# First eight weight slots multiplied unsplit with the whole h, a ring of eight for the modulation's tiles, decay sums four places later

## What was changed

The first eight weight slots (`EARLY`, six before) are not split any more: TensorE multiplies the landed weights with `xT`, both as plain float32, one matmul where three passes stood. Their landing places are freed by TensorE's use of the slot. They leave `stop` open, as the accumulations go on with split slots. The splits ahead of h blocks 8 to 15 on ScalarE, VectorE and GpSimd are gone; slots nine and ten are split among these blocks, where slots seven and eight were. The ring of the modulation has eight places instead of six. The decay itself (`gate_decay`) keeps its place on VectorE; its sums (`cumulate`) and what follows them come four places later on every engine.

```diff
-ADA_RING = 6
+ADA_RING = 8
-EARLY, EARLY_MORE = 6, 8
+EARLY, EARLY_MORE = 8, 10
...
-SPLIT = [slot[0] != "gate" and not (slot[0] == "out" and slot[2] in WHOLE) for slot in SLOTS]
+SPLIT = [n >= EARLY and slot[0] != "gate" and not (slot[0] == "out" and slot[2] in WHOLE) for n, slot in enumerate(SLOTS)]
...
-        PLACES.append(8 if at > WINDOW_END else 4)
+        PLACES.append(8 if at > WINDOW_END else 6 if at < EARLY else 4)
...
# ScalarE
-            steps += [..., (g0 + 18, gate_sums), (g0 + 20, gate_last)]
+            steps += [..., (g0 + 22, gate_sums), (g0 + 24, gate_last)]
...
             mod_row(3)
-            for n in range(EARLY):
-                split_hi(act, n)
...
# VectorE
-            steps += [(g0 + 12, gate_in), (g0 + 14, gate_beta), (g0 + 15, gate_decay), (g0 + 19, gate_rest), (g0 + 22, gates_there)]
+            steps += [(g0 + 12, gate_in), (g0 + 14, gate_beta), (g0 + 15, gate_decay), (g0 + 23, gate_rest), (g0 + 26, gates_there)]
...
             mod_row(3)
-            for n in range(EARLY):
-                split_lo(dve, n, "lo_dve")
             mod_col(3)
...
# GpSimd
-            for n in range(EARLY):
-                split_lo(pool, n, "lo_pool")
...
# TensorE
-            steps += [..., (PLACE[HEAD0] + GATES_LATE + 17, cumulate)]
+            steps += [..., (PLACE[HEAD0] + GATES_LATE + 21, cumulate)]
...
+                    if not SPLIT[n]:
+                        pe.wait_ge(s["h_full"], k + 1)
+                        ins = mm(ps[:, ui % 2, :], landing(n)[:, w], xT[:, k, :], start=k == 0, stop=False)
+                        continue
...
+                if not SPLIT[n]:
+                    pe.wait_ge(s["h_full"], k + 1)
+                    mm(ps[:, 2 + b % 2, :], xT[:, k, OWN], landing(n), start=k == 0, stop=False).then_inc(s["used"], 1)
+                    return
```

More of the change, by code:

```diff
@@ L128 @@
            "tail": (*range(IN_H, LANDINGS), *range(RAW), 6, 7, 10, 11)}
-ADA_ROUNDS = [0] * RAW + [len(range(r, len(ADA), ADA_RING)) for r in range(ADA_RING)] + [0] * (LANDINGS - RAW_MORE)
+ADA_ROUNDS = [0] * RAW + [len(range(r, len(ADA), ADA_RING)) for r in range(ADA_RING)] + [0] * (LANDINGS - RAW - ADA_RING)
 LAND, LAND_VALUE, LAND_BEFORE = [], [], []
@@ L945, in tanh_set @@
                 act.add_instruction(mybir.InstLoadActFuncSet(name=nc.get_next_instruction_name(), act_func_set_id=EXP_TANH_SET, engine=mybir.EngineType.Activation))
-            steps += [(g0 + 9, beta_rows), (g0 + 13, gate_exps), (g0 + 15, gate_ln), (g0 + 16, tanh_set), (g0 + 18, gate_sums), (g0 + 20, gate_last)]
+            steps += [(g0 + 9, beta_rows), (g0 + 13, gate_exps), (g0 + 15, gate_ln), (g0 + 16, tanh_set), (g0 + 22, gate_sums), (g0 + 24, gate_last)]
             def mod_row(c):
@@ L1572, in gates_there @@
                 pool.wait_ge(s["gates"], GATE_STEP["gates"])
-            steps += [(PLACE[HEAD0] + GATES_LATE + 12, take_over), (PLACE[HEAD0] + GATES_LATE + 22, gates_there)]
+            steps += [(PLACE[HEAD0] + GATES_LATE + 12, take_over), (PLACE[HEAD0] + GATES_LATE + 26, gates_there)]
             for k in range(KT // 2):
                 h_low(k)
-            for n in range(EARLY):
-                split_lo(pool, n, "lo_pool")
             for k in range(KT // 2, KT, 2):
@@ L1863, in cumulate @@
                 ins.then_inc(s["gates"], 1)
-            steps += [(PLACE[HEAD0] + GATES_LATE + 8, beta_rows), (PLACE[HEAD0] + GATES_LATE + 10, beta_turn), (PLACE[HEAD0] + GATES_LATE + 17, cumulate)]
+            steps += [(PLACE[HEAD0] + GATES_LATE + 8, beta_rows), (PLACE[HEAD0] + GATES_LATE + 10, beta_turn), (PLACE[HEAD0] + GATES_LATE + 21, cumulate)]
             steps.sort(key=lambda x: x[0])
@@ L1917, in unit @@
                         pe.wait_ge(s["ada_row"], 8)
-                if ui < 2:
+                if ui < 2 and SPLIT[n]:
                     h_ready(pe, 4 * c + quarter)
```

## The computation

```python
mod = silu(c) @ ada_w + ada_b
shift, scale, gate = jnp.split(mod, 3, axis=-1)
h = rms_norm(x, norm_w) * (1 + scale[:, None, :]) + shift[:, None, :]
z = h @ w_in            # q|k|v of branch A, its gate, beta and decay logits; branch B; merge gates
beta = jax.nn.sigmoid(b_raw)
g = -jnp.exp(a_log) * jax.nn.softplus(a_raw + dt_bias)
G = jnp.cumsum(g, axis=-1)      # within blocks of 64 frames; gated DeltaNet uses exp(G)
# ... branch A (gated DeltaNet), branch B (band attention), then
merged = sigmoid(m_a) * (o_a @ w_proj_a) + sigmoid(m_b) * (o_b @ w_proj_b)
y = x + gate[:, None, :] * (merged @ w_out)
```

## The kernel as it stood

| what | before |
|---|---|
| time, median of 3 runs | 1035.46 us (1034.53 to 1035.92) |
| profiled execution, its own time | 1037.78 us |
| span of its slowest core (core 1) | 1036.0 us |
| spans of the cores | 1011.2 to 1036.0 us |
| TensorE busy | 933.9 us (90%) |
| VectorE, ScalarE, GpSimd busy | 559.9, 437.8, 568.3 us |
| HBM read | 197.20 MB |

### Profiler output for the unedited kernel

The page is one execution under the profiler, slowest core; times in us unless marked ns, Lnnn a source line. Parts: engine busy times, 40 slices in busy tenths (PEclk is TensorE's granted clock), DMA queues, the critical chain, the costliest instruction groups (busy, mean ns, idle before and its releaser), DMA issues.

```text
span 1036.0 us, 17098 instructions; the slowest of 8 cores (1011.2 to 1036.0 us)
## 1 busy us (share of the span) xinstructions
PE 933.9 (90%) x6436; PEld 677.5 (65%) x6436; DVE 559.9 (54%) x965; ACT 437.8 (42%) x955; POOL 568.3 (55%) x515
## 2 busy tenths in 40 slices
PE   2787788789999999999999999999979999989997
PEld 0232135667777787777778777677747887768664
DVE  1012254466655747566574756733774537636954
ACT  1231023535544454454535446543424334336743
POOL 2001146476857667675766768854784347734532
PEclk9888888889999999999999999999999999999999
DMA  9897983465544556465555655756669576677996
GB/s 243 290 326 228 303 276 92 121 175 157 169 142 139 150 170 188 144 176 152 151 145 167 189 150 164 209 168 186 195 189 257 173 220 210 149 220 216 274 279 210
DMA packets 145285, 200.98 MB, mean 194 GB/s; under 512 B 11293, under 2 KB 79126, under 8 KB 144564
## 3 DMA queue, kind: packets, MB, share of 16 engines
q1 hardware_dynamic: 136704, 184.59, 60.8%
q10 hardware_dynamic: 8052, 14.66, 4.8%
q0 software_dynamic: 448, 0.65, 0.5%
HBM read 197.20 MB, written 2.66 MB: 193 GB/s over the span
## 4 chain that ended last, share of the span: by engine, by line
PE 64%; DMA 12%; DVE 11%; POOL 6%; issue 4%; ACT 3%; SPq 0%; ACTq 0%; DVEq 0%; POOLq 0%
PE ps L1907 29%; PE ps L1931 15%; DMA wide_raw<-in_ada_w 9%; PE ps L1654 3%; PE ps L1900 3%; PE ps L1596 3%; POOL wlo L615 2%; PE ps L1725 1%; PE ps L1712 1%; DMA qB<-in_w_out 1%; PE ps L1992 1%; PE ps L1926 1%; DVE wlo L615 1%; DVE xT L1387 1%; ACT whi L608 1%
## 5 line engine op out<-in xcount | busy, mean ns | idle before, releaser
L1907 PE MATMUL ps<-whi,H 128*128 128x512 f32 x876 | 320.3, 415 | 17.1 <-POOL wlo L615 10.9
L615 POOL TENSOR_TENSOR wlo<-raw,whi 128x512 fp32r<-128x512 f32 x147 | 208.9, 1431 | 140.5 <-ACT whi L608 140.2
L1907 PEld LDWEIGHTS ps<-whi,H 128*128 128x128 f32 x876 | 165.3, 189 | 64.4 <-POOL wlo L615 18.2
L608 ACT ACTIVATE whi<-raw 128x512 fp32r<-128x512 f32 x234 | 143.5, 632 | 112.0 <-PE ps L1907 67.2
L1907 PE MATMUL ps<-wlo,H 128*128 128x512 f32 x438 | 172.0, 393 | 0.0
L1931 PE MATMUL ps<-H,whi 128*128 128x512 f32 x352 | 120.2, 423 | 1.3 <-POOL wlo L615 1.3
L1900 PE MATMUL ps<-wide_raw,cz 128*32 128x512 f32 x256 | 77.2, 792 | 37.3 <-DMA wide_raw<-in_ada_w 35.9
L615 DVE TENSOR_TENSOR wlo<-raw,whi 128x512 fp32r<-128x512 f32 x87 | 75.2, 866 | 56.7 <-ACT whi L608 56.3
L1907 PEld LDWEIGHTS ps<-wlo,H 128*128 128x128 f32 x438 | 83.1, 190 | 16.1 <-issue 4.1
L615 POOL TENSOR_TENSOR Ol<-raw,Oh 128x512 fp32r<-128x512 f32 x49 | 72.9, 1495 | 20.0 <-ACT Oh L608 19.9
L1561 POOL TENSOR_TENSOR H<-xT,H 128x512 fp32r<-128x512 f32 x12 | 17.7, 1483 | 116.9 <-ACT H L912 116.9
(11 more groups left out here) (334 smaller groups left out, 1828.8 us busy)
## 6 DMA issues: line engine op xcount, KB each, us to landing
raw<-in_w_in SPq DMA_DIRECT2D x286, 256.0 KB, 4.3
wide_raw<-in_ada_w SPq DMA_DIRECT2D x64, 512.0 KB, 9.8
gB<-in_w_in SPq DMA_DIRECT2D x34, 256.0 KB, 3.1
qB<-in_w_in SPq DMA_DIRECT2D x32, 256.0 KB, 3.1
vB<-in_w_in SPq DMA_DIRECT2D x32, 256.0 KB, 5.0
late_raw<-in_w_out SPq DMA_DIRECT2D x32, 256.0 KB, 10.2
gB<-in_ada_w SPq DMA_DIRECT2D x30, 256.0 KB, 3.1
raw<-in_ada_w SPq DMA_DIRECT2D x22, 256.0 KB, 4.8
```

The costliest lines, as they stand in the source:

```text
L608: act.activation(for_split(part(n, 0), n), for_split(landing(n), n), ACT.Copy).then_inc(s["hi"], 1)
L615: eng.tensor_tensor(for_split(part(n, 1), n), for_split(landing(n), n), for_split(part(n, 0), n).bitcast(F32), ALU.subtract).then_inc(s[se ...
L1907: ins = mm(out, x, part(n, low), start=first and m == 0, stop=final and m == 2)
```

## Forecast, written ahead of the run

TensorE was taken to be busy in nearly every slice after about 220 us and to wait before, so time won earlier reaches the end. 4.9 + 2.7 - 1 + 1 = 7.6 us, so 1028 us, between 1023 and 1033.5.

## On the chip

Faster: a run takes 1.5% less time than it did.

The changed kernel takes 1018.34 us (median of 4 runs, 1016.06 to 1024.2), and the kernel before, timed beside it, 1035.69 us. The ratio is 0.9847, with a 95% interval of 0.9809 to 0.9885: faster by 1.5%, some 16 us of 1035.7 (11.9 to 19.8). The forecast was 1028 us, between 1023 and 1033.5, so the time lies outside the range, and the change brought about twice what was expected of it.

What follows compares the result with a forecast made beforehand.

Steps and rivals of the forecast that it cites:

- the unsplit slots: Modulation's end to the beta rows: TensorE reaches the beta rows near 168 us instead of 172.72, 4.9 us won.
- the later decay sums: Wait of 4.90 us before the decay sums: four places, 2.7 us of matmuls, go ahead of them; 2.7 us won.
- given back behind them: Between 190 and 220 us, GpSimd's low parts fall short of TensorE's needs; 1 us lost.
- the ring: Modulation's transfers: two more places shorten their one hole, perhaps by 1 us, as all cores load at once.
- The direction: Whole kernel: faster by over 0.2% with chance 0.83, within 0.2% 0.09, slower 0.08.
- the first term: The 4.9 us from the unsplit slots, between the modulation's end and the beta rows.
- one hole in the transfers: Page's fourth slice, modulation's transfers: 7 tenths there, 9 around it; two more places shorten it, perhaps by 1 us.
- Its fear: All 17 plain matmuls at half clock (29 us), late refills of landings 0 to 5: 1040 us; slower had chance 0.08.
- the last h low part: VectorE's last eight h blocks, beginning at about 147 us, with GpSimd idle at first: end at 161 us, 165 before.

## Review

### Why the time fell further than the prediction said

The prediction had four terms: 4.9 us from the unsplit slots, 2.7 from the later decay sums, 1 given back behind them, 1 from the ring; 7.6 us in all. The direction and the first term held. Two terms were mis-sized, the ring's and that of the later sums, and the measured gain, about 16 us (11.9 to 19.8), comes from three parts of similar size: TensorE's idle time at three places of the first 200 us, and the lower clock behind two of them.

**The ring of eight: forecast 1 us, measured 4 to 4.5.** This was the step that failed by most. With six places put back in the changed kernel it took 1022.9 us against 1018.9 with seven on the same chip, and eight places alone in the kernel before gave a ratio of 0.9957 (0.9928 to 0.9985), 4.4 us. The prediction looked at one hole in the transfers, in the fourth slice (78 to 104 us) of one core's page, and took most of it away again because all cores load at once. That hole was there, and a second one as large lay earlier, from 30 to 45 us, where the same page shows an 8 between two nines: the fourth and fifth tiles of ada_w land late on every core, TensorE takes the tiles in order and waits for them (4.8 to 9.2 us at the longest on seven cores, 15.38 on one), and with six places the transfers ran dry behind them, at 250 GB/s (mean of the cores, 30 to 45 us) where 297 to 304 were had with eight. From 75 to 105 us it was 282 and 294 GB/s with six places and 302 to 311 with seven or eight. Six of eight cores were under 270 GB/s from 30 to 45 us before, and the aggregate had room: the rate of the other stretches, 313 to 334 GB/s, did not fall when the holes were filled. Seven places did as much as eight (1018.86 us).

**The unsplit slots: forecast 4.9 us, measured 4.8 in the trace.** From the modulation's last matmul to the beta rows it is 28.6 us before and 23.8 after (median of the cores), and 28.9 with the splits put back. The 17 matmuls took 16.0 us on core 0 (forecast 16.1), and the wait of 3.79 us for the ninth slot's low part is gone. So is the half clock behind that wait. In the kernel before, core 1, the passes between the wait and the beta rows ran like this:

```profile
169.83 1.06 PE L1931 MATMUL ps<-H,whi 128*128 128x512 f32 x2
...
170.68 0.63 PE L1931 MATMUL ps<-H,wlo 128*128 128x512 f32 x1
```

Two passes take 0.85 us there, and the way from 165.82 to the beta rows took 6.90 us, where the changed kernel needs 4.59 (154.57 to 159.16). The prediction gave 5 us for it (163 to 168) without a word on the clock: its first term came out with a gain in it that it did not name. Its fear, that the plain matmuls run at half clock throughout, came true for the first four at most, which took 5.38 us instead of 3.60. By the times the splits put back cost between 2 and 5 us. One part of the reasoning was too hopeful and did no harm: the last h low part was to be ready 4 us earlier, at 161 instead of 165. Counted from the modulation's end (135.99 on core 0) it came at 154.4, 18.4 us behind it, where it was 20.9 before (144.31 to 165.17 on core 1). In the changed kernel ScalarE waited 2.93 us in this chain for a weight slot whose place TensorE now frees by its matmuls and no longer a split; but TensorE itself was busy with the unsplit slots until 154.57, so this cost nothing.

The Trainium skill's page "FP8 and Floating Point Precision", section "TensorE Precision Notes", has full float32 as four passes through the array. The trace agrees: from start to start 0.86 us for a matmul (145.53 to 148.97 for four) against 0.23 for a pass, 3.7 to one.

The Trainium skill's page "SBUF — State Buffer", section "SBUF: two separate sides", says that a VectorE instruction with two SBUF inputs and a GpSimd instruction that reads SBUF lock each other out of a shared pair of ports for the length of an instruction. The h blocks agree: the first three took 1.66 us each before (4.97 from 149.20), beside GpSimd's low parts, and 0.69 us each after (2.08 from 138.98), with GpSimd idle but for the end of them. GpSimd before, core 1:

```profile
146.02 4.20 POOL L615 TENSOR_TENSOR wlo<-raw,whi 128x512 fp32r<-128x512 f32 x3 [12.35 <-ACT whi L608]
150.18 1.73 POOL L615 TENSOR_TENSOR Ol<-raw,Oh 128x512 fp32r<-128x512 f32 x1
151.88 1.74 POOL L1561 TENSOR_TENSOR H<-xT,H 128x512 fp32r<-128x512 f32 x1
```

**The later sums: forecast 2.7 less 1, measured 4.5 to 6.** The wait in front of the decay sums fell from 4.89 to 2.08 us (means of the eight cores), as forecast. With the sums alone put back to their old place the stretch from them to the end was 842.4 us, against 837.9 in the mean of three kernels with late sums, and to a heads' step some 90 us behind the sums it was 96.5 against 90.5 to 91.4 us. What was given back behind them, within 50 us, was 0.4 us, not 1 (waits of 3.4 us before and 3.8 after). The term that is missing is the clock. With the sums at their old place TensorE waited 4.85 us, and behind that the passes started every 0.42 us and not every 0.23, the lower of TensorE's two levels (1.2 GHz against 2.4), from the sums at 178.0 us until about 183.2; with a wait of 1.73 us the sums and the passes right behind them ran at full clock. Filling the wait with 20 passes whose result is not used, and changing nothing else, left the way to the sums as long as it was and made the way behind them shorter: to that heads' step 93.5 us and not 96.5, and to the end 839.7 and not 842.4. So the clock is 2.5 to 3 us of what the late sums bring, about half, and the idle time the rest. The prediction priced the low clock as a danger to the new matmuls and never as a cost of the waits that it took away. The same holds in front of the sums: from the modulation's end to the sums the granted clock fell short of full by 4.5 us x full speed before and 1.7 after (means of the cores).

The Trainium skill's page "TensorE: Matmul & The Clock Gate", section "HAM oscillation — how this bites in real kernels", describes this: a wait for data lets the clock fall, and the next piece of work starts at half speed. The traces agree, with 0.42 against 0.23 us a pass behind the wait of 4.85 us.

The main cause of the outcome is thus idle time of TensorE removed at three places of the first 200 us (waits for the modulation's tiles, for the ninth slot's low part, for the decay), with the lower clock behind the last two, and passed on to the end, since TensorE is busy throughout behind them. The three parts sum to 4.4 + 4.8 + 4.5 = 13.7 us, and to 15 with the upper figure for the sums; the measured 16 us has an interval that begins at 11.9, so nothing more need be looked for, but each part is known to a few microseconds only, and whether one of 2 us is still unnamed is open. Also open is what makes the fourth and fifth tile of the modulation late between 15 and 32 us.

### What to carry to other kernels

Price a wait of the bounding engine at more than its length: here 4.9 us idle cost another 2.5 to 3 in the half clock behind it, and even useless matmuls in the wait made the way behind it shorter. Size a ring that is used up in order by its worst late transfer and not by its mean: six places held 313 GB/s and more from 45 to 75 us, and two late tiles emptied them on most cores; a seventh was enough. And look for holes in the transfers from the very start of the span and on several cores, not in one slice of one page.

### What was not expected of the hardware

The eight cores moved 250 GB/s each in the mean in the hole from 30 to 45 us and 297 to 304 with the ring of eight, while neighbouring stretches stayed at 313 to 334: the transfers of eight cores left that room. Just ahead of it, from 15 to 30 us, the DMA engines of the kernel before were busy 96% of the time and moved only 262 GB/s a core, and from 45 to 75 us they were busy 98% and moved 313 to 322 (means of the cores). The earlier stretch is slow and not empty, and a longer ring leaves it at 279. The start of the modulation's last matmul differed by up to 20 us between cores in one execution (125.0 to 144.6 us before, 128.2 to 138.5 after), with the same 64 tiles to load.
